# Two time phases in a depthwise convolution, a regrouped RWKV front, and a state step with three buffers

### What does this kernel compute?

```python
def _conformer_conv(h, buf, w_pw1, b_pw1, w_dw, b_dw, ln_g, ln_b, w_pw2, b_pw2):
    u = h @ w_pw1 + b_pw1
    u = u[..., :D_MODEL] * jax.nn.sigmoid(u[..., D_MODEL:])
    full = jnp.concatenate([buf.astype(u.dtype), u], axis=1)
    c = lax.conv_general_dilated(full, w_dw[:, None, :], window_strides=(1,), padding='VALID',
        dimension_numbers=('NWC', 'WIO', 'NWC'), feature_group_count=D_MODEL) + b_dw
    mu = jnp.mean(c, axis=-1, keepdims=True)
    var = jnp.mean(jnp.square(c - mu), axis=-1, keepdims=True)
    cn = (c - mu) * lax.rsqrt(var + LN_EPS) * ln_g + ln_b
    return jax.nn.silu(cn) @ w_pw2 + b_pw2, full[:, -30:]

def _wkv7_step(S, inp):
    r_t, w_t, k_t, v_t, kk_t, a_t = inp
    sa = jnp.einsum('bhvk,bhk->bhv', S, -kk_t)
    S = (S * w_t[:, :, None, :] + sa[..., None] * (kk_t * a_t)[:, :, None, :]
         + v_t[..., None] * k_t[:, :, None, :])
    return S, jnp.einsum('bhvk,bhk->bhv', S, r_t)
...
    r, k, v = xr @ w_r, xk @ w_k, xv @ w_v        # xr, xk, xv: h mixed with the row before it
    decay = jnp.exp(-jnp.exp(-softplus(-(w0 + jnp.tanh(xw @ w1) @ w2)) - 0.5))
    a = sigmoid(a0 + (xa @ a1) @ a2)
    kk = k * k_k;  kk = kk / max(norm_per_head(kk), L2_EPS)
    k = k * (1.0 + (a - 1.0) * k_a)
```

### Which lines change?

Convolution: the gated values of a block are written to `uT` with even and odd columns apart; selection matmuls (`sel`) put the two phases of 64 channels onto the 128 partitions, ScalarE evicts them to `X`, and a tap matmul has a weight with four 64x64 diagonals, which handles two inputs and two outputs of time at once: 2 x 16 matmuls of half the tile's columns in the place of 31 of all of them. The layer norm works in that layout; `back` and `h_ev` return to channels on partitions before the second pointwise product. Front: the halves go by weight (all k, all r, all v), the normalised rows of the second tile are all made before the mixing, and two products per block (`kt`, `at`) move from VectorE to GpSimd, between its weight loads. State step: three buffers, two of `T2`, the first part of a piece ahead of the second part of the piece before, and the group-norm vectors loaded three at a time after each piece.

```diff
-    cT = sb("cT", [128, 8, 64], F32)
+    cT = sb("cT", [128, 8, 56], F32)
     cX = sb("cX", [128, 8, 8], F32)
+    wD = sb("wD", [128, 8, 2, 32], BF16)
+    aD = sb("aD", [128, 8, 2, 3], F32)
+    blk1 = sb("blk1", [128, 128], BF16)
...
-    gluj = area(37120, [2, 736], BF16)
-    dg = area(40064, [2, 31, 128], BF16)
-    sgt = area(55936, [2, 384], F32)
-    lsq = area(59008, [2, 384], BF16)
-    lcb = area(60544, [2, 384], BF16)
-    lmean = area(62080, [2, 384], F32)
-    lrstd = area(65152, [2, 384], F32)
-    lt1 = area(68224, [2, 384], F32)
...
+    X = area(37120, [2, 2, 368], BF16)
+    dg = area(40064, [2, 2, 2048], BF16)
+    sgt = area(56448, [2, 384], F32)
+    lst = area(59520, [2, 2, 2, 192], BF16)
+    lmean = area(62592, [2, 192], F32)
+    lrstd = area(65664, [2, 192], F32)
+    lt1 = area(68736, [2, 384], F32)
...
     CG = area(OA + 3072, [3, 128], F32)
-    Ss = area(OA + 4608, [2, 8, 64], F32)
+    Ss = (area(OA + 4608, [8, 64], F32), area(OA + 6656, [8, 64], F32), area(OT, [8, 64], F32))
     Tm = (area(OA + 8704, [8, 64], F32), area(OT + 4096, [8, 64], F32))
-    T2 = area(OA + 10752, [8, 64], F32)
...
+            def sel(s):
+                t = s % 2
+                h = TT[t][1] // 2
+                w.wait_ge(*at("c_glu", g, s))
+                if g == 0 and t == 0:
+                    w.wait_ge(*at("dvm.c_pad", s // 2))
+                if s >= 2:
+                    w.wait_ge(*at("c_x", g, s - 2))
+                else:
+                    w.wait_ge(*at("nrm_ln", 0, g, t))
+                for q in range(2):
+                    for ph in range(2):
+                        m = e.matmul(ps[6 + t][ph * 64:(ph + 1) * 64, q * h:(q + 1) * h], identb[:, q * 64:(q + 1) * 64], uT[:, t, ph * h:(ph + 1) * h], True, True)
+                m.then_inc(*sig("c_sel", g, s))
+
+            def taps(s, a=0, b=2):
                 j, t = s // 2, s % 2
                 c0, n = TT[t]
-                w.wait_ge(*at("c_dg", g, j))
+                h = n // 2
                 w.wait_ge(*at("dvm.c_halo", g, j))
-                w.wait_ge(*at("c_glu", g, s))
-                if g == 0 and t == 0:
-                    w.wait_ge(*at("dvm.c_pad", j))
+                w.wait_ge(*at("c_x", g, s))
                 if j > 0:
                     w.wait_ge(*at("cae.c_ev", g, s - 2))
-                for tap in range(a, b):
-                    m = e.matmul(ps[2 + t][:, 0:n], dg[:, j % 2, tap, :], gluj[:, j % 2, c0 + tap:c0 + tap + n], tap == 0, tap == 30)
-                if b == 31:
+                for q in range(a, b):
+                    w.wait_ge(*at("c_dg", g, j, q))
+                    for i in range(16):
+                        m = e.matmul(ps[2 + t][:, q * h:(q + 1) * h], dg[:, j % 2, q, i * 128:(i + 1) * 128],
+                                     X[:, j % 2, q, c0 // 2 + i:c0 // 2 + i + h], i == 0, i == 15)
+                if b == 2 and g == 0 and t == 0:
+                    w.wait_ge(*at("kd.s_add", j))
+                    for q in range(2):
+                        for ph in range(2):
+                            m = e.matmul(ps[2 + t][(1 - ph) * 64:(2 - ph) * 64, q * h:q * h + 8], identf[:, q * 64:(q + 1) * 64],
+                                         phases(sred[:, j, :])[:, ph, :], True, True)
+                if b == 2:
                     m.then_inc(*sig("c_tap", g, s))
             def lsum(s):
                 j, t = s // 2, s % 2
-                n = TT[t][1]
-                if j == 0:
-                    w.wait_ge(*at("nrm_ln", 0, g, t))
+                h = TT[t][1] // 2
                 w.wait_ge(*at("c_cb", g, s))
-                e.matmul(ps[4 + t][:, 0:n], onesb[:], lcb[:, t, 0:n], j == 0, j == 7)
                 w.wait_ge(*at("cae.c_sq", g, s))
-                e.matmul(ps[6 + t][:, 0:n], onesb[:], lsq[:, t, 0:n], j == 0, j == 7).then_inc(*sig("c_ls", g, s))
+                for q in range(2):
+                    m = e.matmul(ps[4 + t][:, 0:2 * h], blk1[:], lst[:, t, q, :, 0:h], j == 0 and q == 0, j == 7 and q == 1)
+                m.then_inc(*sig("c_ls", g, s))
+
+            def back(t, k):
+                h = TT[t][1] // 2
+                b = (6 if t == 0 else 4) + k % 2
+                w.wait_ge(*at("c_si", g, t, k))
+                if k >= 2:
+                    w.wait_ge(*at("c_hb", g, t, k - 2))
+                elif t == 0:
+                    w.wait_ge(*at("c_x", g, 15))
+                else:
+                    w.wait_ge(*at("cla.c_mean", g, t))
+                    w.wait_ge(*at("cld.c_var", g, t))
+                for hf in range(2):
+                    for q in range(2):
+                        m = e.matmul(ps[b][q * 64:(q + 1) * 64, (1 - hf) * h:(2 - hf) * h], identb[:, hf * 64:(hf + 1) * 64], yT[:, k % 2, q * h:(q + 1) * h], True, True)
+                m.then_inc(*sig("c_bk", g, t, k))
...
                 if s == 17:
-                    taps(15, 0, 16)
+                    taps(15, 0, 1)
                     lsum(14)
-                    taps(15, 16, 31)
+                    taps(15, 1, 2)
                 elif s >= 2 and s < 17:
                     taps(s - 2)
                 if s >= 3 and s != 17:
...
                     m.then_inc(*sig("p2_mm", g, i))
-                    if o == 3:
-                        w.wait_ge(*at("cld.c_var", g, t))
-                    if o >= 3:
-                        nrm(1, g, t, o - 3, n)
-                    elif t == 1 and o == 0:
-                        for k in (5, 6, 7):
-                            nrm(1, g, 0, k, TT[0][1])
-            for k in (5, 6, 7):
+                    if t == 0:
+                        if o >= 1:
+                            back(1, o - 1)
+                    elif o < 4:
+                        nrm(1, g, 0, 2 * o, TT[0][1])
+                        nrm(1, g, 0, 2 * o + 1, TT[0][1])
+                    else:
+                        nrm(1, g, 1, o - 4, n)
+            for k in (4, 5, 6, 7):
...
+                def decay(i):
+                    p, hh = i // 2, i % 2
...
+                for i in range(6 if t == 0 else 4):
+                    decay(i)
                 w.wait_ge(*at("f_lg", g, t))
                 for o in range(8):
                     if o >= 2:
                         w.wait_ge(*at("f_a", g, t, o - 2))
                     e.matmul(ps[2 + o % 2][:, 0:n], W2A2[64:128, o * 128:(o + 1) * 128], lo1[64:128, 0:n], True, True).then_inc(*sig("f_am", g, t, o))
+                if t == 1:
+                    decay(4)
+                    decay(5)
...
+                def unit(o):
+                    hf, oi = o // 4, o % 4
+                    w.wait_ge(*at("fgd.f_ssl", g, t, hf))
+                    if oi < 2:
+                        w.wait_ge(*at("lmb.f_pc", g, t, o + 2))
+                    else:
+                        w.wait_ge(*at("f_kkn", g, t, o - 2))
+                    e.matmul(ps[4 + o % 2][:, 0:n], indT[0:8, oi, :], ssh[0:8, 0:n], True, False)
+                    e.matmul(ps[4 + o % 2][:, 0:n], indT[0:8, oi, :], ssl[0:8, 0:n], False, True).then_inc(*sig("f_rb", g, t, o))
+
+                for h in (0, 4):
+                    proj_k(h)
+                    proj_k(h + 1)
+                    k_sum(h)
+                    proj_k(h + 2)
+                    k_sum(h + 1)
+                    proj_k(h + 3)
+                    k_sum(h + 2)
+                    proj_r(h)
+                    k_sum(h + 3)
+                    proj_r(h + 1)
+                    proj_r(h + 2)
+                    s_sum(h)
+                    proj_r(h + 3)
+                    s_sum(h + 1)
+                    proj_v(h)
+                    s_sum(h + 2)
+                    proj_v(h + 1)
+                    unit(h)
+                    s_sum(h + 3)
+                    proj_v(h + 2)
+                    unit(h + 1)
+                    proj_v(h + 3)
+                    unit(h + 2)
+                    unit(h + 3)
             if g == 0:
                 w.wait_ge(*at("f_vT", g, 1, 7))
                 w.wait_ge(*at("fsa.f_sv", 7))
...
+            def x_ev(s):
+                j, t = s // 2, s % 2
+                c0, n = TT[t]
+                h = n // 2
+                if j >= 2:
+                    w.wait_ge(*at("c_tap", g, 2 * (j - 2) + 1))
+                    w.wait_ge(*at("c_gt", g, j - 2))
+                w.wait_ge(*at("c_sel", g, s))
+                w.on(e.activation(X[:, j % 2, :, 15 + c0 // 2:15 + c0 // 2 + h], two_q(ps[6 + t][:, 0:n]), AF.Copy)).then_inc(*sig("c_x", g, s))
+
             def evict(s):
...
                 w.wait_ge(*at("c_tap", g, s))
-                w.on(e.activation(cbuf[:, j, c0 + a:c0 + n], ps[2 + t][:, a:n], AF.Identity, bias=cv(R_BDW, j))).then_inc(*sig("cae.c_ev", g, s))
+                for q in range(2):
+                    i = w.on(e.activation(cbuf[:, j, c0 + q * h:c0 + (q + 1) * h], ps[2 + t][:, q * h:(q + 1) * h], AF.Identity, bias=aD[:, j, q, 0:1]))
+                i.then_inc(*sig("cae.c_ev", g, s))
                 if s >= 2:
```

(194 more changed lines are left out.)

388 lines of the change are left out of this document (180 added, 208 removed).

### What did one profiled run look like?

How to read it: one execution, slowest core, us unless ns; L and a number is a source line. 1 busy time by engine, 2 the same in 40 slices (tenths; PEclk the granted TensorE clock), 3 DMA queues, 4 the chain that set the end, 5 groups by cost and what they waited for, 6 DMA issues and landing times.

```text
span 2879.6 us, 66085 instructions; the slowest of 8 cores (2849.1 to 2879.6 us)
## 1 busy us (share of the span) xinstructions
PE 2379.6 (83%) x28270; PEld 1552.2 (54%) x28270; DVE 1372.4 (48%) x2520; ACT 1015.1 (35%) x1915; POOL 342.4 (12%) x382
## 2 busy tenths in 40 slices
PE   3988996766787779899967669998989987667999
PEld 2555652466354456466535654666646644563566
DVE  4545256445453664543564546414453455454531
ACT  2144243355431032431433553313253244454321
POOL 1000000111212520000001112100000000112100
PEclk7999997888698989999877888999989987797999
DMA  9828315620276363271456013817156065502531
GB/s 177 118 30 118 59 19 86 108 47 4 46 103 94 116 155 45 38 130 25 62 83 107 5 31 51 135 49 144 31 88 105 1 91 73 89 5 46 86 51 41
DMA packets 169055, 207.89 MB, mean 72 GB/s; under 512 B 8860, under 2 KB 134044, under 8 KB 167843
## 3 DMA queue, kind: packets, MB, share of 16 engines
q0 software_dynamic: 151312, 170.40, 38.4%
q1 hardware_dynamic: 17459, 33.27, 3.9%
HBM read 353.08 MB, written 16.58 MB: 128 GB/s over the span
## 4 chain that ended last, share of the span: by engine, by line
PE 65%; DVE 11%; DMA 8%; issue 7%; ACT 5%; POOL 2%; SPq 1%; DVEq 0%; POOLq 0%; ACTq 0%
PE pp L518 14%; PE pp L534 13%; PE pp L704 9%; PE pp L429 8%; PE pp L415 4%; DMA ring<-w_in 3%; DMA ring<-w_r 3%; PE pp L963 2%; PE pp L632 2%; PE pp L653 2%; PE pp L642 1%; PE pp L351 1%; PE pp L672 1%; DMA AR<-g 1%; PE pp L711 1%
## 5 line engine op out<-in xcount | busy, mean ns | idle before, releaser
L534 PE MATMUL pp<-AR 128*128 128x384 bf16 (+2 forms) x3072 | 476.0, 315 | 0.0
L518 PE MATMUL pp<-AR,ring 128*128 128x320 bf16 (+2 forms) x3072 | 460.9, 313 | 16.2 <-DMA ring<-w_in 14.1
L704 PE MATMUL pp<-AR 64*64 64x64 bf16 x13200 | 316.5, 205 | 156.6 <-issue 106.7
L518 PEld LDWEIGHTS pp<-AR,ring 128*128 128x128 bf16 x3072 | 301.4, 98 | 174.8 <-issue 22.0
L704 PEld LDWEIGHTS pp<-AR 64*64 64x64 bf16 x13200 | 292.0, 121 | 182.0 <-issue 179.9
L534 PEld LDWEIGHTS pp<-AR 128*128 128x128 bf16 x3072 | 303.0, 99 | 158.1
L1702 DVE TENSOR_TENSOR AR<-pp,AR 128x384 bf16<-128x384 f32 (+2 forms) x384 | 199.3, 521 | 257.9 <-ACT AR L1199 257.0
L1087 ACT ACTIVATE sq<-hT 128x384 bf16<-128x384 f32 (+2 forms) x240 | 113.3, 490 | 530.1 <-DVE hT L1708 440.9
L1199 ACT ACTIVATE AR<-pp 128x384 f32<-128x384 f32 (+2 forms) x384 | 177.4, 462 | 296.3 <-PE pp L518 263.0
L429 PE MATMUL pp<-AR 128*128 128x384 bf16 (+1 forms) x1488 | 230.9, 312 | 0.0
L1929 DVE TENSOR_TENSOR AR<-pp,AR 128x512 bf16<-128x512 f32 x165 | 111.2, 689 | 164.7 <-PE pp L704 161.5
(11 more groups left out here) (271 smaller groups left out, 3327.7 us busy)
## 6 DMA issues: line engine op xcount, KB each, us to landing
AR<-w_out POOLq DMA_DIRECT2D x48, 1024.0 KB, 16.4
ring<-w_in POOLq DMA_DIRECT2D x48, 1024.0 KB, 11.7
ring<-w_pw POOLq DMA_DIRECT2D x24, 512.0 KB, 8.4
ring<-w_k POOLq DMA_DIRECT2D x12, 1024.0 KB, 9.9
ring<-w_r POOLq DMA_DIRECT2D x12, 1024.0 KB, 12.9
ring<-w_v POOLq DMA_DIRECT2D x12, 1024.0 KB, 13.7
AR<-xp SPq DMA_DIRECT2D x15, 512.0 KB, 7.2
y_p<-AR SPq DMA_DIRECT2D x15, 512.0 KB, 10.6
```

The lines of the kernel that those rows point to most:

```text
L518: m = e.matmul(ps[b][:, 0:n], wt[:, k, fi * 128:(fi + 1) * 128], hnb[:, k, c0:c0 + n], k == 0, k == 7)
L534: m = e.matmul(ps[b][:, 0:n], wo[:, f, o * 128:(o + 1) * 128], hid[t][:, f, 0:n], f == 0, f == 31)
L704: m = e.matmul(ps[bank][q, j * 64:(j + 1) * 64], l[q, j, :], r[q, j, :], pi == 0, pi == len(pairs) - 1)
```

### How fast was the old version?

| what | value |
|---|---|
| time, median of 3 | 2891.52 us (2887.92 to 3092.32) |
| profiled execution | 2881.14 us; span of its slowest core 2879.6 us |
| TensorE matmul busy | 2379.6 us (83%) |
| VectorE, ScalarE, GpSimd busy | 1372.4, 1015.1, 342.4 us |
| granted TensorE clock, per core | 0.889 to 0.897 |
| tap matmuls (L429) | 1488, 230.9 us busy |
| diagonal weights (L1584, VectorE) | 24, 4282 ns each |
| second MLP, first group, 900 to 1040 us (seven stretches of 20 us added) | TensorE 89.9 us busy of 140 |

### What was predicted before the run?

TensorE was taken to set the convolution's time, a serial VectorE-GpSimd loop the state step, and TensorE's waits for mixing to slow the front: 2889 - 68 (convolution) - 46 (state step) - 30 (front) = 2745 us, range 2690 to 2810.

### Did it help?

New time over old: 0.9629, so faster.

Against runs of the kernel before on the same chip the changed kernel takes 0.9629 of the time (95% interval 0.9587 to 0.9671): 2779.26 and 2780.26 us, where the kernel before takes 2881 to 2892 us. In three of its five executions the cores of one die ran at a lower clock and the time was 2850 to 2974 us; the ratio leaves these out. The forecast was 2745 us, range 2690 to 2810: the direction holds and the time lies inside, but of the 144 us forecast about 107 came.

A forecast was written before the change was run, and what follows sets the result against it.

The forecast's parts named there:

- The taps: Convolution: 32 half-width matmuls per tile replace 31 full-width; 95 us less taken between 111 and 82, selection matmuls add 15.
- The tail of the convolution: Behind the taps: the extra hop through TensorE and ScalarE (back, eviction) adds 4 us per group, 12 us.
- The state step: First group only: earlier start saves 22 us, steps falling from 6.6 to 5.0 us save 24; about 46 us less.
- The front: RWKV front: normalised rows first and two products per block on GpSimd save 10 us per group, 30 us.
- The strongest way to the other side: Half-width matmuls gain nothing (about 150 ns), GpSimd delays each front 15 us: about 2915 us; no separate chance given.

### Why was the prediction right, and where it was wrong?

The main cause of the gain is the convolution: half-width tap matmuls cost about half of full-width ones. 1536 of them took 126.4 us of TensorE, where 1488 had taken 230.9 us, and the three convolution bodies, which TensorE bounds, lost 82.9 us, where the cores' mean span fell by 101 us. Their tails gave 26.7 us back. With the convolution's part alone the kernel took 0.9778 (0.975 to 0.9806) of the time before, with the front's part alone 0.9852 (0.9815 to 0.9889): the front's 51.6 us are nearly as much as the 56.2 us net of the convolution.

- *The taps: 95 us less, between a stream-bound 111 and a load-bound 82, and 15 us for the selection matmuls.* Right: 104.5 us less and 16.6 us more. The weight load's mean of 97 ns did not bound matmuls spaced 76 to 88 ns. In the bodies 82.9 us arrived, against 80 forecast (the taps' saving was somewhat larger than assumed, which made up for what group 0 lacked); groups 1 and 2 gave 30.7 and 30.3 us, group 0 only 21.9 us, where TensorE waited 5.4 us for the samples' taps on VectorE and did 64 small matmuls more.
- *The tail of the convolution: 4 us more per group.* The direction was right, the size too small: 8.9 us per group, 26.7 in all. The forecast priced a hop; what came was mostly work on TensorE, whose busy time in the tails rose from 83.2 to 107.8 us (21.3 us of it the return matmuls, 5.3 us the first tile's product at a lower granted clock), while its idle time went from 40.2 to 42.4 us. Of the 26.7 us, 16.3 stand where the second tile's return matmuls (8.6 us, with 7.8 us of waits for ScalarE) lie between those of the first tile's product, and 4.5 us where ScalarE sets the pace with 1.33 us per block, which VectorE had set with 1.06.
- *The state step: 22 us at the start and 24 us in the steps.* This is the step of the prediction that failed. The stage lost 6.1 us, not 46. The start gave 15 us. The pieces were to fall from 6.6 to 5.0 us, "at TensorE's or VectorE's own" pace, for which no row stood, and rose to 7.0 us. Two causes were shown. First, SyncE issued the next load behind the store, which waits for the add: with the load first the piece took 6.18 us and the stage 131.0 us in place of 139.8. Second, VectorE's own pace was read where GpSimd stood still beside it: once both ran, VectorE's add and product took 1.48 and 1.57 us in place of 0.69 each. With GpSimd's two operations cut to an eighth on top, which leaves out 7/8 of one term of the state update, the piece took 4.48 us and the stage 108.3 us. So VectorE's own pace was 4.48 us, and what the forecast missed was the price of the overlap itself: the serial loop had kept the two engines out of each other's way. A third thing was left out of the sum: the third buffer lies in the memory of the final norm's diagonals, which GpSimd therefore builds behind the state step and not ahead of it; the end of the stage grew by 5.8 us, read from the traces alone.
- *The front: 10 us less per group, from the rows first and two products on GpSimd.* Right in direction, too small: 17.2 us per group. With the rows interleaved again the second tiles took 29.4 us more in all, so that reordering alone gave 9.8 us per group: of the 29.4, about 19 us were idle time of TensorE and 10 us the same matmuls at a granted clock of 0.783 in place of 0.846, which the forecast did not count. With the two products back on VectorE the fronts took 430.6 us against 430.3: that half of the reason was wrong. The remaining 22 us or so are left to the order by weight and the rest of the front's edit; they were got by subtraction and not by a run of their own.
- *What the sum left out:* the other stages were 13.3 us longer together: 10.8 us in the recurrences up to the second MLPs, 8.2 us in the first halves of these, and 6.9 us less in the first halves of the first MLPs. Why wasn't tested. Executions of the kernel before on another chip were 9 to 15 us longer than the one compared here, so that part of it may be no effect of the change.

The strongest way to the other side, matmuls at 150 ns and fronts delayed by weight loads behind GpSimd's work, did not come about: 82 ns on average, and fronts that were shorter by 51.6 us.

In sum: 68, 46 and 30 us were forecast, 56, 6 and 52 came, and 13 us were given back elsewhere. That the total lies inside the range is in part luck: the state step gave 40 us less than forecast, and the front's 22 us more, of which the forecast had the wrong half of the reason, made up for about half of it.

### What carries over to other kernels?

Before forecasting an overlap of two engines, take their durations from a place where both already run: an engine's time read beside an idle neighbour isn't its time beside a busy one. After deepening a buffer, follow the queue that issues its loads: here a load issued behind a store that waited for the newest result had no lead, third buffer or not. Ask too whose memory the new buffer takes, and who must now wait for it. And where TensorE bounded a stage, replacing matmuls by half as wide ones paid in full (82.7 us less busy, 82.9 us less time), while rearranging the data back cost 26.7 us in the tails, most of it TensorE's own work.

### What did the runs show of the hardware?

- VectorE stands still behind an operation of GpSimd when it has two operands in SBUF: add and product of 128x512 rose from 0.69 to 1.48 and 1.57 us, and in the front a product of 128x384 rose from 550 to 1294 ns. VectorE's operation ends 0.54 us after GpSimd's, so that it waits for nearly all of it. Reductions, with one operand, stayed at 0.686 us, and a residual add with one operand in PSUM and one in SBUF stayed at 0.48 to 0.50 us while GpSimd ran. A product that starts first keeps its length: 0.68 us, with GpSimd's operation starting 0.23 us behind it. The Trainium skill, "SBUF — State Buffer", section "SBUF: two separate sides", says the same: the port pair that the two engines share is an exclusive lock, which the one that starts first holds for the whole instruction, and VectorE needs it when it has two inputs in SBUF and GpSimd's operation reads SBUF. These traces agree on VectorE's side.
- Matmuls with a new 128x128 bf16 weight each were spaced 88 ns at 192 columns, 76 ns at 160, 168 ns at 384 and 142 ns at 320, although one weight load is recorded with 97 ns in every case: the loads don't bound the stream at these widths (granted clock in these stages 0.975 to 0.985).
- Selection matmuls into 64 output partitions cost 8.7/96 = 91 ns at 192 columns, as much as a tap matmul of 192 columns into all 128 partitions (88 ns).
- The granted clock of a stretch moved with TensorE's waits: with 19 us more of idle time in the fronts' second tiles (normalised rows made one by one between the mixing operations) it was 0.783 in place of 0.846, and the same matmuls took 10 us more of busy time.
